# RG-LRU halves in a new order, with norm squares on GpSimd and the last feed-forward group by token blocks

**Trace summary.** The page is one execution under the profiler, slowest core; times in us unless marked ns, Lnnn a source line. Parts: engine busy times, 40 slices in busy tenths (PEclk is TensorE's granted clock), DMA queues, the critical chain, the costliest instruction groups (busy, mean ns, idle before and its releaser), DMA issues.

```text
span 3014.2 us, 33970 instructions; the slowest of 8 cores (3005.1 to 3014.2 us)
## 1 busy us (share of the span) xinstructions
PE 2682.3 (89%) x13549; PEld 1212.4 (40%) x13792; DVE 1389.8 (46%) x2325; ACT 916.3 (30%) x1758; POOL 374.6 (12%) x612
## 2 busy tenths in 40 slices
PE   5899999677779999997999999688887889999996
PEld 1344443233234444433444444355544444444442
DVE  1423443677744323455333336655555544442346
ACT  3111012466641110132101113266665663101113
POOL 0110010233321100101000000122111310101000
PEclk8999999888889999999999999799998899999998
DMA  7442272000034432502334304311112700534203
GB/s 158 46 49 21 34 103 36 1 1 1 0 42 52 47 35 28 57 15 27 38 37 47 43 1 139 78 36 21 30 25 67 154 1 1 60 39 49 35 8 112
DMA packets 230877, 133.61 MB, mean 44 GB/s; under 512 B 187840, under 2 KB 197312, under 8 KB 230592
## 3 DMA queue, kind: packets, MB, share of 16 engines
q0 software_dynamic: 200192, 82.85, 23.8%
q1 hardware_dynamic: 30528, 48.59, 5.0%
HBM read 189.08 MB, written 16.78 MB: 68 GB/s over the span
## 4 chain that ended last, share of the span: by engine, by line
PE 75%; DVE 11%; ACT 5%; issue 4%; DMA 2%; POOL 1%; SPq 1%; another core or an unknown queue 1%; DVEq 0%; ACTq 0%; POOLq 0%
PE ps L694 74%; DVE R L1005 6%; ACT R L854 4%; DVE R L1008 3%; DMA R<-ffn_w_in 1%; DVE R L1001 1%; SPq L1350 1%; POOL R L1282 1%; DVE EC L1209 0%; POOL R L1292 0%; DMA R<-diff_w_o 0%; ACT L854 0%; ACT EC L854 0%; DMA R<-R 0%
## 5 line engine op out<-in xcount | busy, mean ns | idle before, releaser
L694 PE MATMUL ps<-R 128*128 128x512 bf16 (+4 forms) x13201 | 2594.1, 355 | 255.5 <-POOL R L1282 68.0
L694 PEld LDWEIGHTS ps<-R 128*128 128x128 bf16 (+1 forms) x13440 | 1183.0, 99 | 1653.7 <-issue 230.4
L854 ACT ACTIVATE R<-ps 128x512 bf16<-128x512 f32 (+6 forms) x1148 | 569.8, 545 | 1782.6 <-PE ps L694 1710.6
L1008 DVE TENSOR_TENSOR R<-R,ps 128x512 bf16<-128x512 f32 x352 | 242.0, 688 | 996.0 <-ACT R L854 996.0
L1005 DVE SCALAR_TENSOR_TENSOR R<-ps,R 128x512 f32<-128x512 f32 x672 | 461.6, 691 | 207.2 <-PE ps L694 202.8
L1005 DVE SCALAR_TENSOR_TENSOR R<-R,EC 128x512 bf16<-128x512 f32 (+2 forms) x480 | 282.2, 645 | 28.5 <-ACT R L854 22.1
L1241 POOL DMA_DIRECT2D R<-ffn_w_in x88 | 110.4, 1277 | 1409.4 <-PE ps L694 1401.6
L854 ACT ACTIVATE R<-R 128x512 bf16<-128x512 f32 (+1 forms) x348 | 191.0, 621 | 127.0 <-PE ps L694 98.2
L1008 DVE TENSOR_TENSOR R<-ps,R 128x512 f32<-128x512 f32 x160 | 103.6, 686 | 146.4 <-PE ps L694 120.4
L1310 POOL TENSOR_TENSOR R<-R,EC 128x128 bf16<-128x128 bf16 x256 | 104.7, 425 | 433.9 <-ACT R L854 431.0
L694 PE MATMUL ps<-R,EC 128*128 128x512 bf16 x220 | 83.8, 431 | 58.4 <-ACT R L854 45.5
(11 more groups left out here) (29 smaller groups left out, 177.0 us busy)
## 6 DMA issues: line engine op xcount, KB each, us to landing
R<-ffn_w_in POOLq DMA_DIRECT2D x88, 512.0 KB, 7.7
R<-ffn_w_out POOLq DMA_DIRECT2D x88, 256.0 KB, 11.7
h_spill<-R SPq DMA_DIRECT2D x4, 2048.0 KB, 8.8
R<-R SPq DMA_DIRECT2D x256, 32.0 KB, 1.9
R<-h_spill SPq DMA_DIRECT2D x4, 2048.0 KB, 19.7
outT<-R SPq DMA_DIRECT2D x4, 2048.0 KB, 7.0
R<-xT SPq DMA_DIRECT2D x3, 2048.0 KB, 30.9
R<-rg_w_in POOLq DMA_DIRECT2D x2, 2048.0 KB, 26.7
```

Source lines behind the costliest of these rows:

```text
L694: return q.go(e.matmul(out, lhsT, rhs, start=first, stop=final, skip_group_check=shared))
L854: return q.go(e.activation(out, in_, func, bias=bias, scale=scale))
L1008: return q.go(e.tensor_tensor(out, in0, in1, op))
```

**Old kernel.**

| | before |
|---|---|
| time, median of 3 runs | 3015.65 us |
| the profiled execution's own time | 3016.55 us |
| span of that execution on the core that the profile shows | 3014.2 us |
| PE busy | 2682.3 us (89%) |
| DVE busy | 1389.8 us (46%) |
| ACT busy | 916.3 us (30%) |
| POOL busy | 374.6 us (12%) |

**Reference program.**

```python
for l in range(2):
    if l == 1:
        k1, k2, v = shared_kv(h, kv_norm, w_kv, cos, sin)
    h = h + 0.5 * swiglu_ffn(rmsnorm(h, ffn1_norm[l]), ...)   # 1024 -> 2 x 2816 -> 1024
    u = rmsnorm(h, mix_norm[l])
    h = h + (rglru_block(u, ...) if l == 0 else diff_attn_layer(u, k1, k2, v, ...))
    h = h + 0.5 * swiglu_ffn(rmsnorm(h, ffn2_norm[l]), ...)
return rmsnorm(h, final_norm)

# rglru_block
gate_branch, xb = split(u @ w_in + b_in)
gate_branch = gelu(gate_branch)
xb = causal_depthwise_conv(xb, conv_w, conv_b)        # 4 taps
gate_x, gate_a = sigmoid(block_diagonal(xb) + gate_b)
a = exp(8 * gate_a * log_sigmoid(lam))
h = scan(h_t = a_t * h_{t-1} + sqrt(1 - a_t^2) * gate_x * xb)
return (h * gate_branch) @ w_out + b_out
```

**Change tried.**

- In the last group of every feed-forward all four ups of a token block are followed by that block's downs; the norm of the block before is placed between the ups. "sq" is a new step that holds the first four squares of a norm; "n1" keeps the other four, the sum and the root.
- In the first feed-forward three chunks of RG-LRU's first half are taken in the last token block.
- Inside RG-LRU the casts of a half's first two chunks stand before the exponentials of the half before, the convolution has seven buffers in place of six, and the banks of xm are named by the order.
- The history of the convolution is written by ScalarE from PSUM (before: by GpSimd from XB); GpSimd still puts it into XB, in a step of its own, "hi".
- The squares of four norm blocks within RG-LRU go from ScalarE to GpSimd; they stand at the end of the odd halves.
- The 256 constants of the attention's lambda come by a transfer of their own, and an unused fourth part of C16 is dropped, which makes the room for the seventh buffer.

```diff
@@ ffn_order
+        for tb in range(NTB):
+            if tb:
+                yield "sq", k, tb - 1
+            yield "up", s, grp[0], tb
+            if (s, tb) == (0, 3):
+                yield "xm", 0, 0, 6
+            yield "up", s, grp[1], tb
+            if tb:
+                yield "n1", k, tb - 1, 7
+            if (s, tb) == (0, 1):
+                yield ("setup",)
+            if tb >= 2:
+                yield "n2", k, tb - 2
+            if (s, tb) == (0, 3):
+                yield "hi", 0, 0
+                yield "xe", 0, 0, 6
+                yield "cv", 0, 0
+                yield "hi", 0, 1
+                yield "xm", 0, 1, 6
+            for m in grp[2:]:
+                yield "up", s, m, tb
+            if (s, tb) == (0, 3):
+                yield "xe", 0, 1, 6
+                yield "cv", 0, 1
...
+                yield "ca", 0, 0
+                yield "ca", 0, 1
+                yield "xm", 0, 2, 6
+                yield "xe", 0, 2, 6
+            for mo in range(KD):
+                yield "down", s, gi, mo, tb
...
+POOL_SQUARES = [(1, 3), (2, 0), (2, 1), (2, 2)]
@@ rg_order, for each half i, with j = i + 1
         if more:
-            yield "xe", j, 1
+            yield "xe", j, 1, 1
             yield "cv", j, 1
-            yield "xm", j, 3
+            yield "hi", j, 2
+            yield "xm", j, 3, 1
+            yield "ca", j, 0
+            yield "ca", j, 1
...
         yield "ex", i, 0
-        yield "lm", i, 0
         if more:
-            yield "xe", j, 2
-            yield "ca", j, 0
-            yield "ca", j, 1
+            yield "xe", j, 2, 0
+            yield "cv", j, 2
+            yield "hi", j, 3
             yield "gt", j, 0
             yield "gt", j, 1
...
+        yield "lm", i, 0
         yield "sc", i, 0
...
         yield "sc", i, 1
-        if more:
-            yield "cv", j, 2
...
         yield "hg", i, 0
         yield "hg", i, 1
+        if i % 2:
+            yield ("sq",) + ((1, 3) if i == 1 else (2, i // 2 - 1))
         yield "ex", i, 1
-        yield "lm", i, 1
-        if i == 0:
-            yield "n1", 1, 2, 7
-        elif i == 1:
-            yield "n1", 1, 3, 7
-        elif i % 2:
-            yield "n1", 2, i // 2 - 1, 7
         if more:
-            yield "xe", j, 3
+            yield "xe", j, 3, 1
+            yield "cv", j, 3
+            yield "ca", j, 3
...
+        yield "lm", i, 1
...
         yield "sc", i, 2
         yield "sc", i, 3
-        if more:
-            yield "cv", j, 3
-            yield "ca", j, 3
         yield "hg", i, 2
         yield "hg", i, 3
         if more:
             yield "gb", j, 0, 6
-            if i % 2:
+        if i % 2:
+            yield ("n1",) + ((1, 3) if i == 1 else (2, i // 2 - 1)) + (7,)
+            if more:
                 yield "gb", j, 1, 7
@@ buffers
-        XCR = [view(R2, o, F32, (NB,)) for o in (69632, 71680, 73728, 16384, 65536, 67584)]
+        XCR = [view(R2, o, F32, (NB,)) for o in (69632, 71680, 73728, 16384, 65536, 67584, 77888)]
@@ ScalarE, xe
-                        q.wait_ge(hist_out, chunk_before(i, c))
-                    act(XB[:, 3:3 + NB], PS(c % 2), AF.Identity, ...)
+                    act(XB[:, 3:3 + NB], PS(bank), AF.Identity, ...)
+                    q.wait_ge(hist_in, (i, c))
+                    act(dv("hist", 3 * ch, 3), PS(bank, NB - 3, NB), AF.Identity, ...)
@@ GpSimd
+                elif what in ("sq", "n1") and st[1:3] in POOL_SQUARES:
+                    k, tb = st[1:3]
+                    for c in range(4) if what == "sq" else range(4, KD):
+                        q.wait_ge(added, h_final(k, tb, c))
+                        q.wait_ge(summed, (k, tb, c - 4) if c >= 4 else before(k, tb) + (c + 4,))
+                        q.go(e.tensor_tensor(SQ[c % 4], HT0[:, c, ts(tb)], HT0[:, c, ts(tb)], ALU.mult))...
```

More of the change, by code:

```diff
@@ L30 @@
                   ("rg_b_in", 16), ("rg_conv_w", 32), ("rg_conv_b", 8), ("rg_gate_b", 16),
-                  ("rg_lambda", 8), ("rg_b_out", 8), ("subln", 1), ("dlam", 256)):
+                  ("rg_lambda", 8), ("rg_b_out", 8), ("subln", 1)):
     CV[_name] = _c
@@ L123, in ffn_order @@
     if s == 0:
-        yield "n1", 0, 0, 7
+        for st in norm1(0, 0):
+            yield st
         yield "n2", 0, 0
-        yield "n1", 0, 1, 7
+        for st in norm1(0, 1):
+            yield st
     for tb in range(NTB):
@@ L134, in ffn_order @@
             if tb < 2:
-                yield "n1", 0, tb + 2, 7
+                for st in norm1(0, tb + 2):
+                    yield st
         elif tb == 0:
             yield "n2", k, 2
-            yield "n1", k, 3, 7
+            for st in norm1(k, 3):
+                yield st
         elif tb == 1:
@@ L146, in ffn_order @@
     for gi, grp in enumerate(FGROUPS):
+        final = gi == len(FGROUPS) - 1
         for m in grp if gi else ():
@@ L149, in ffn_order @@
                 yield "win", s, m + 3
-            for tb in range(NTB):
+            for tb in range(NTB) if not final else ():
                 yield "up", s, m, tb
-        if gi + 1 < len(FGROUPS):
+        if not final:
             for m in FGROUPS[gi + 1]:
@@ L157, in ffn_order @@
                     yield "down", s, gi, mo, tb
[L158 to L175, removed]
@@ L178, in norm_behind @@
[L178 to L183, removed]
+            continue
+        if s == 0:
+            yield ("rg_weights",)
+        k = OUT_NORM[s]
+        for tb in range(NTB):
[22 more added lines that the diff above has]
+                yield "cv", 0, 1
+                yield "hi", 0, 2
+                yield "ca", 0, 0
[4 more added lines that the diff above has]
+                yield "down", s, gi, mo, tb
@@ L187, with norm1 @@
+def norm1(k, tb, bank=7):
+    yield "sq", k, tb
+    yield "n1", k, tb, bank
+POOL_SQUARES = [(1, 3), (2, 0), (2, 1), (2, 2)]
 NHALF = 2 * NTB
 def rg_order():
[L195 to L207, removed]
@@ L208, in rg_order @@
-    yield "xm", 1, 1
+    yield "gt", 0, 0
+    yield "gt", 0, 1
+    yield "cv", 0, 2
+    yield "hi", 0, 3
+    yield "xm", 0, 3, 6
+    yield "xe", 0, 3, 6
+    yield "ca", 0, 2
+    yield "cv", 0, 3
+    yield "hi", 1, 0
+    yield "ca", 0, 3
+    yield "gb", 0, 0, 6
+    yield "gb", 0, 1, 7
+    yield "xm", 1, 0, 0
+    yield "xm", 1, 1, 1
     for i in range(NHALF):
@@ L218, in rg_order @@
         if more:
-            yield "xe", j, 0
+            yield "xe", j, 0, 0
             yield "cv", j, 0
+            yield "hi", j, 1
         yield "ge", i, 0, 6
@@ L226, in rg_order @@
         if more:
-            yield "xm", j, 2
+            yield "xm", j, 2, 0
         yield "ge", i, 1, 7
         yield "gb", i, 2, 6
-        if out:
-            yield "om", tb, 0, 7
         for c in range(2, 4):
@@ L243, in rg_order @@
         if out:
[L244 to L248, removed]
+            yield "om", tb, 0, 7
+            yield "om", tb, 1, 6
+        if i == 0:
+            yield "n2", 1, 1
+        elif i in (1, 3):
             yield "n2", 1, 2 + i // 2
@@ L251, in rg_order @@
             yield "n2", 2, i // 2 - 2
+        if out:
+            yield "oe", tb, 0, 7
+            yield "om", tb, 2, 7
         yield "ex", i, 0
-        yield "lm", i, 0
         if more:
-            yield "xe", j, 2
-            yield "ca", j, 0
-            yield "ca", j, 1
+            yield "xe", j, 2, 0
+            yield "cv", j, 2
+            yield "hi", j, 3
             yield "gt", j, 0
@@ L260, in rg_order @@
         if out:
-            yield "oe", tb, 1, 7
-            yield "om", tb, 3, 7
+            for mo in range(1, 3):
+                yield "oe", tb, mo, 7 - mo % 2
+                yield "om", tb, mo + 2, 7 - mo % 2
+        yield "lm", i, 0
         yield "sc", i, 0
         if out:
-            yield "oe", tb, 2, 6
-            yield "om", tb, 4, 6
+            yield "oe", tb, 3, 6
+            yield "om", tb, 5, 6
         yield "sc", i, 1
         if out:
-            yield "oe", tb, 3, 7
-            yield "om", tb, 5, 7
-        if more:
-            yield "cv", j, 2
[L273 to L277, removed]
+            for mo in range(4, 6):
+                yield "oe", tb, mo, 7 - mo % 2
+                yield "om", tb, mo + 2, 7 - mo % 2
         if more:
@@ L281, in rg_order @@
         yield "hg", i, 1
+        if i % 2:
+            yield ("sq",) + ((1, 3) if i == 1 else (2, i // 2 - 1))
         yield "ex", i, 1
-        yield "lm", i, 1
-        if i == 0:
-            yield "n1", 1, 2, 7
-        elif i == 1:
-            yield "n1", 1, 3, 7
-        elif i % 2:
-            yield "n1", 2, i // 2 - 1, 7
-        if more:
-            yield "xe", j, 3
[L292 to L300, removed]
-        if more:
+        if more:
+            yield "xe", j, 3, 1
             yield "cv", j, 3
             yield "ca", j, 3
+            if j + 1 < NHALF:
+                yield "hi", j + 1, 0
+        yield "lm", i, 1
+        if out:
+            yield "oe", tb, 6, 7
```

(102 more changed lines are left out.)

12 lines of the change are left out of this document (5 added, 7 removed).

**Estimate beforehand.** A serial hand-over between engines was taken to pace RG-LRU, with VectorE's 55.5 us per pair the floor after the change. Gains of 35, 20 and 25 us, less 8 and 7, made 65 us: 2950 us, range 2905 to 2992.

**Outcome.** The edit hardly moved the run time (+0.4%).

The change makes the kernel a little slower: 3029.07 us against 3016.74 us (medians of 7 runs each), a ratio of 1.004 with a 95% interval of 1.0027 to 1.0053.

A forecast was written before the change was run, and what follows sets the result against it.

The forecast's parts named there:

- the price of that wait: RG-LRU, end of each odd half: second four GpSimd squares, some 6.2 us, come after the gated product; TensorE and ScalarE behind.
- the unlikely case: POOL squares hold ScalarE and TensorE 15 us or more per odd half, downs stall several us in four stages: about 3030 us.
- the 8 us that the prediction gave for the norm there: End of RG-LRU: the norm ahead of the next stage's first matmuls takes some 8 us back.
- the gain of the new order of the halves: RG-LRU: early casts, history copy off POOL, seventh buffer; 66 us per pair, 9 less, about 35 us over the stage.
- 20 us from the first half inside the last feed-forward group: Start of RG-LRU: starting its first half inside the last feed-forward group gives perhaps 20 us.
- 18 us from the feed-forward tails: Feed-forward tails: up and down by blocks hide most of the norm under matmuls, 25 us, less about 7 for new waits.

**Why the prediction was wrong.**

A time of 2950 us was predicted, 65 us less; it came out 12 us more.

**The main cause: GpSimd's squares at the end of the odd halves.** The change gave the squares of four norm blocks to GpSimd. With them put back on ScalarE at the same places, and all else left as changed, the kernel's ratio to the one before went from 1.004 to 0.9904, and the span from 3026.7 to 2985.5 us: 41 us. In the changed kernel ScalarE stands idle 17.6 us at the end of an odd half, waiting for the sum of eight squares, and cannot begin the next half's gates; with its own squares it waits 3.4 to 4.3 us and then 0.5 us there. The end of half 1, one engine after the other (ScalarE's last work of the half and its next instruction, VectorE's last scan, GpSimd's last gated products and squares):

```profile
617.18 2.19 ACT L882 ACTIVATE R<-R 128x512 f32<-128x512 f32 x4
636.95 0.60 ACT L882 ACTIVATE R<-ps 128x512 f32<-128x512 f32 x1 [17.58 <-PE ps L722]
...
627.04 1.94 DVE L1144 TENSOR_TENSOR_SCAN R<-R,EC 128x512 f32<-128x512 f32 x1
...
629.73 2.47 POOL L1331 TENSOR_TENSOR R<-R 128x512 bf16<-128x512 f32 x2
632.16 4.02 POOL L1304 TENSOR_TENSOR R<-R 128x512 bf16<-128x512 f32 x4
```

**The step that failed first: the price of that wait.** The prediction named this order, the second four squares behind the gated product with TensorE and ScalarE behind them, and put 6.2 us on the path for each odd half: the time of the four squares alone, within 66 us for a pair of halves. It left 15 us or more to the unlikely case. The four squares took less, 4.0 us. What was put at nothing is what they stand behind in GpSimd's queue. The gated products need VectorE's last scan, which ends at 628.98, 9.6 us after ScalarE's last work; a small gap and the products themselves take the next 3.2 us. With the four squares this is 16.8 of the 17.6 us. With the squares on ScalarE neither the scan nor the products are ahead of the sum. The first four squares are on GpSimd beside those scans and slow them: VectorE's last seven instructions of half 3 took 11.2 us, against 8.1 us with the squares on ScalarE. All in all an odd half fell by 10.1 to 11.0 us with ScalarE's squares. The eight squares of GpSimd add up to about as much (6.3 and 4.0 us), but the first four run beside the scans and do not lengthen the path by their full time; how the 10 us divide was not tested. The last odd half has the next feed-forward's first matmuls behind it: it lost 9.4 us against the kernel before and gained 1.7 us with ScalarE's squares, so this too is GpSimd's price, and the 8 us that the prediction gave for the norm there met it by luck.

The unlikely case, GpSimd's squares holding ScalarE for 15 us or more in each of the four odd halves and the downs of the feed-forwards stalling several us in four stages, was put at about 3030 us, and 3029 us came out. Its first half is what happened (17.6 us in three halves, 15.4 in the last). Its second half is not: up to the last feed-forward the kernel was no faster with three of the four tails put back. So the closeness of the number is in part luck.

**Right in kind, too large in size: the gain of the new order of the halves.** It took TensorE's wait for the casts from 68.0 to 9.2 us, and an even half from 35.1 to 28.5 us; which part the early casts, the seventh buffer and the history have in that was not tested apart. A pair of halves was put at 66 us in place of 75, with 6.2 us for GpSimd's squares in it. It took 80.0 us, and 68.8 us with ScalarE's squares, so the rest of the estimate was too low as well. For the whole stage, from the first gate tanh to the sum of the norm behind it, 27 us less had been given (35 less, 8 back): it took 18.7 us more, and 24.8 us less with ScalarE's squares.

**Wrong: 20 us from the first half inside the last feed-forward group.** It brought 3.3 us: the first tanh came at 558.67 in place of 561.94 (4.0 us by the medians of the eight cores). From 436 us to that tanh TensorE had been busy 112.01 of 126 us, so with the same matmuls ahead of it (487 on record in both kernels) no more than 14 us had been there to gain, and the new order is busy 112.37 of 123 us: it waits for the history writes of the input matmuls it took in (5.9 us in all). The idle time on the stretch should have been the bound of the term. Half 0 itself fell by 8.8 us, 2 more than the other even halves, but a norm that stood in it before now stands ahead of it, so how much of this the early start brought is open.

**Wrong: 18 us from the feed-forward tails** (the last group of each feed-forward, now by token blocks). The 21 and 18 us of idle TensorE in the stretches after the second and third feed-forward were taken for the tail's, and most of them are not. With all tails but the first put back the ratio was 1.0062 against 1.004, with overlapping intervals, and the norms after those two feed-forwards ended no later; only the last tail shows a gain, 3.7 us by the medians of the cores. In the second feed-forward's tail itself (from 1235 us to the norm's last sum) TensorE had waited 4.2 us in all, and 5.6 us with the new order: many short waits for the gated products took the place of a few longer ones. The idle time belongs to the next feed-forward's first group, as here in the changed kernel:

```profile
1399.64 10.69 DVE L1040 SCALAR_TENSOR_TENSOR R<-R,EC 128x512 bf16<-128x512 f32 x16
...
1410.24 1.28 DVE L1043 TENSOR_TENSOR R<-R,ps 128x512 bf16<-128x512 f32 x2
1410.98 1.46 PE L722 MATMUL ps<-R 128*128 128x512 bf16 x3 [5.71 <-DVE R L1043]
```

VectorE does sixteen scalings in a row, for the next block and for the keys and values, and the gated product that frees TensorE's bank stands behind them. In the kernel before the same sixteen stand at 1382.84 and at 1404.33. The change does not touch them. After the third feed-forward the idle time of TensorE is as little changed (17.7 and 16.5 us of 100). Most of it is one wait for VectorE, behind the norm's last sum, in the kernel before and then in the changed one:

```profile
1900.54 11.72 PE L694 MATMUL ps<-R 128*128 128x512 bf16 x48 [11.59 <-DVE R L1008]
...
1915.62 10.88 PE L722 MATMUL ps<-R 128*128 128x512 bf16 x48 [11.55 <-DVE R L1043]
```

**Taken together**, GpSimd's squares cost 41 us and the rest of the change gained 29 us (2985.5 against 3014.2 us), where the prediction had 65 us for all of it. Forecast and result are 77.5 us apart by the profiled spans: 45.7 us in the RG-LRU stage from its first tanh on, 16.7 in the start of the first half, and 15.1 in all that lies behind the stage, the tails above all. Without GpSimd's squares, halves 0 to 6 take 236.6 us in place of 259.7, a gain of 23; the first half starts 4.4 us earlier, and the last half is 1.7 us shorter. The even halves alone carry the gain: with the squares on ScalarE an odd half takes 39.4 to 40.4 us, and it took 33.8 to 40.2 before.

**What to carry to other kernels.**

An engine with little work in the profile is not a free engine: what counts is where its queue stands when others need the result. Before work is moved to it, list what it does in the stretch where the result is waited for, in order, with what each item itself waits for on other engines, and put all of that on the path, not the moved work alone. And before a stretch's idle time is promised to a change, look up which instruction each wait in it ends on, and whether the change touches that instruction.

**What the runs showed of the hardware.**

GpSimd's squares and VectorE's work slowed each other. Four squares took 6.29 us (1.57 us each) while VectorE worked, and 4.03 us (1.01 us each) when it was idle. VectorE in the changed kernel, beside the squares of half 1 (these run from 621.61 to 627.90 us):

```profile
615.93 1.28 DVE L1144 TENSOR_TENSOR_SCAN R<-R,EC 128x512 f32<-128x512 f32 x1
...
622.12 1.52 DVE L1043 TENSOR_TENSOR R<-R 128x512 f32<-128x512 f32 x1
623.68 1.94 DVE L1144 TENSOR_TENSOR_SCAN R<-R,EC 128x512 f32<-128x512 f32 x1
625.55 1.46 DVE L1043 TENSOR_TENSOR R<-R 128x512 f32<-128x512 f32 x1
627.04 1.94 DVE L1144 TENSOR_TENSOR_SCAN R<-R,EC 128x512 f32<-128x512 f32 x1
```

The scan goes from 1.28 us, with GpSimd idle, to 1.94 us. Over all 32 scans of the kernel the mean was 1547 ns, and 1396 ns with the squares on ScalarE. It was 1543 ns before the change, when no squares were on GpSimd: its other work counts as well. The Trainium skill, "SBUF — State Buffer", section "Who interferes with whom", says that a VectorE instruction with two SBUF inputs and a GpSimd instruction that reads SBUF contend, since VectorE's second input comes through a read interface that the two share. The durations here agree: a scan grew from 1.28 to 1.94 us, a square from 1.01 to 1.57 us.

The same squares took ScalarE 2.19 us for four, 0.55 us each, when they were put back: GpSimd needs about twice that undisturbed (1.01 us) and three times beside VectorE (1.57 us). The Trainium skill, "GPSIMD Engine Reference", section "3.1 Elementwise — side-by-side cycle accounting", gives GpSimd 1.96 times VectorE's time for an addition of two float tensors of 2048 elements; no run here shows these two engines at quite the same operation. The nearest are two multiplications of 128x512 float tensors, each with the other engine at most at small copies: 0.68 us on VectorE into float32, and 1.24 us on GpSimd into bfloat16 (the gated products, 2.48 us for two), a ratio of 1.8.
